# Stick-breaking heads: the sums over later keys as rounded products of a high and a low part

### Which function is being tuned?

```python
def stick_breaking_attention(q, k, v):
    ...
        strict = key_pos[None, :] < qpos[:, None]
        z = jnp.einsum("bqhd,bkhd->bhqk", qb, k, ...) * scale
        log_beta = jax.nn.log_sigmoid(z)
        log_one_minus = jnp.where(strict, jax.nn.log_sigmoid(-z), 0.0)
        log_stick = lax.cumsum(log_one_minus, axis=3, reverse=True) - log_one_minus
        a = jnp.where(strict, jnp.exp(log_beta + log_stick), 0.0)
        return jnp.einsum("bhqk,bkhd->bqhd", a.astype(v.dtype), v)
```

### Which lines change?

DVE now splits the masked logarithms of a head: a copy into `stick_c_high` (type fp32r) and a subtraction into `stick_c_low`, in the same step in which it masks them. TensorE makes four rounded products, the triangle and the block of ones with the high part and then with the low part, all summed in the same bank, in place of two f32 products. The triangle and the ones are copied once into fp32r tiles. `stick_c_high` lies where `stick_a` lies, and `stick_c_low` where `stick_c` lies. The function `split` is there already and is shown below the diff.

```diff
@@ tiles
+    SCH = at("stick_c_high", [P, 2, 384], F32R, placed["probs_first"])
+    SCL = at("stick_c_low", [P, 2, 384], F32R, placed["mixed_cols"])
+    LATER_R = at("later_rounded", [P, P], F32R, base + 205 * K1)
+    ONES_R = at("ones_rounded", [P, P], F32R, base + 205 * K1 + 512)
@@ TensorE
         def sb_sums(n):
 
-            pe.wait_ge(f_dve, 2 * n + 1)
+            pe.wait_ge(sums_rounded, 1)
+            pe.wait_ge(sb_low, n + 1)
             if n % 4 == 0:
                 pe.wait_ge(a_act, 8 * (n // 4) + 8)
-            c = SC[:, n % 2, :]
-            nc.tensor.matmul(BK[1][:, 0:384], const("later"), c, start=True, stop=False, skip_group_check=True)
-            nc.tensor.matmul(BK[1][:, P:TOK], const("ones"), c[:, TOK:384], start=False, stop=True,
-                             skip_group_check=True).then_inc(sb_summed, 1)
+            for part_, c in enumerate((SCH[:, n % 2, :], SCL[:, n % 2, :])):
+                nc.tensor.matmul(BK[1][:, 0:384], LATER_R[:, :], c, start=part_ == 0, stop=False, skip_group_check=True)
+                ins_ = nc.tensor.matmul(BK[1][:, P:TOK], ONES_R[:, :], c[:, TOK:384], start=False, stop=part_ == 1,
+                                        skip_group_check=True)
+            ins_.then_inc(sb_summed, 1)
@@ DVE
+        def sums_round():
+            steps.inc(V.tensor_copy(LATER_R[:, :], const("later")))
+            V.tensor_copy(ONES_R[:, :], const("ones")).then_inc(sums_rounded, 1)
+
@@ DVE, second_stage
                         V.tensor_tensor(diagonal(c), diagonal(c), const("strict").unsqueeze(1).to_broadcast([P, 2, P]),
                                         ALU.mult).then_inc(f_dve, 1)
+                        v.wait_ge(f_dve, 2 * n + 1)
+                        split(SCH[:, r, :], SCL[:, r, :], c, sb_low)
@@ DVE, beside the projections
+                if n == 3 and s == 2:
+                    sums_round()
```

More of the change, by code:

```diff
@@ L368, in build @@
     sb_abs, sb_act = sem("sb_abs"), sem("sb_act")
+    sb_low, sums_rounded = sem("sb_low"), sem("sums_rounded")
     x_rows = sem("x_rows")
```

### Where does the old version spend its time?

One profiled execution on the slowest core, in us unless ns is written; L12 is line 12 of the kernel. 1 busy time (PEld: TensorE's weight loads), 2 busy tenths in 40 slices (PEclk: granted clock), 3 DMA queues, 4 the chain that ended last, 5 costly groups with the idle time before them and its releaser, 6 DMA issues.

```text
span 2001.2 us, 31101 instructions
## 1 busy us (share of the span) xinstructions
PE 1989.1 (99%) x11977; PEld 1728.7 (86%) x11977; DVE 1314.0 (66%) x1926; ACT 977.3 (49%) x1439; POOL 72.8 (4%) x84
## 2 busy tenths in 40 slices
PE   9999999999999999999999999999999999999998
PEld 8998889988888888888999988888888888888887
DVE  6998877566666666578767756555555545555555
ACT  5654555354545454455456456544344434434443
POOL 2000122000000000100000001000000000000000
PEclk9999999999999999999999999999999999999999
DMA  9337568546464645756555555566666666666663
GB/s 293 96 133 264 167 202 260 160 136 187 126 194 129 188 144 167 247 154 197 166 168 155 155 168 190 177 188 191 197 189 189 191 192 189 189 197 181 195 192 107
DMA packets 203220, 360.75 MB, mean 180 GB/s; under 512 B 25392, under 2 KB 33936, under 8 KB 202448
## 3 DMA queue, kind: packets, MB, share of 16 engines
q1 hardware_dynamic: 200944, 351.82, 57.1%
q0 software_dynamic: 1664, 5.97, 0.9%
q10 hardware_dynamic: 480, 1.10, 0.1%
HBM read 355.96 MB, written 2.10 MB: 179 GB/s over the span
## 4 chain that ended last, share of the span: by engine, by line
PE 87%; DVE 7%; issue 1%; ACT 1%; POOL 0%; POOLq 0%; DVEq 0%; ACTq 0%
PE acc L533 36%; PE acc L537 9%; PE banks L567 9%; PE acc L567 9%; PE banks L533 8%; PE banks L570 4%; PE acc L570 4%; DVE w_high_low L1864 2%; PE banks L1013 1%; PE banks L986 1%; PE acc L585 1%; PE acc L607 1%; PE banks L999 1%; PE banks L1065 1%; PE banks L1089 0%
## 5 line engine op out<-in xcount | busy, mean ns | idle before, releaser
L1864 DVE TENSOR_TENSOR w_high_low<-raw,w_high_low 128x1024 fp32r<-128x1024 f32 x646 | 791.1, 1233 | 598.9 <-ACT w_high_low L1232 596.3
L1232 ACT ACTIVATE w_high_low<-raw 128x1024 fp32r<-128x1024 f32 x646 | 680.1, 1059 | 710.5 <-PE acc L533 293.4
L533 PE MATMUL acc<-w_high_low,x_high_low 128*128 128x512 f32 x1608 | 387.2, 396 | 0.4 <-DVE w_high_low L1864 0.4
L533 PEld LDWEIGHTS acc<-w_high_low,x_high_low 128*128 128x128 f32 x1608 | 299.4, 188 | 63.2 <-issue 0.8
L533 PE MATMUL acc<-w_high_low,h_high 128*128 128x512 f32 x1088 | 292.1, 390 | 0.2 <-DVE w_high_low L1864 0.2
L537 PE MATMUL acc<-x_high_low,w_high_low 128*128 128x256 f32 x2064 | 261.5, 285 | 0.0
L537 PEld LDWEIGHTS acc<-x_high_low,w_high_low 128*128 128x128 f32 x2064 | 251.7, 191 | 1.8
L567 PE MATMUL acc<-x_high_low,w_high_low 128*128 128x512 f32 x768 | 241.9, 396 | 0.4
L567 PE MATMUL banks<-x_high_low,w_high_low 128*128 128x512 f32 x768 | 241.2, 395 | 0.0
L533 PEld LDWEIGHTS acc<-w_high_low,h_high 128*128 128x128 f32 x1088 | 203.0, 188 | 41.9 <-issue 0.6
L570 PEld LDWEIGHTS banks<-x_high_low,w_high_low 128*128 128x128 f32 x768 | 144.3, 188 | 34.1
(11 more groups left out here) (393 smaller groups left out, 1655.3 us busy)
## 6 DMA issues: line engine op xcount, KB each, us to landing
raw<-in_b_w_in SPq DMA_DIRECT2D x128, 512.0 KB, 3.8
raw<-in_w_mlp_in SPq DMA_DIRECT2D x128, 512.0 KB, 3.7
raw<-in_w_mlp_out SPq DMA_DIRECT2D x128, 512.0 KB, 4.7
raw<-in_w_in SPq DMA_DIRECT2D x96, 512.0 KB, 3.7
raw<-in_kv_w SPq DMA_DIRECT2D x48, 512.0 KB, 4.2
raw<-in_a_w_in SPq DMA_DIRECT2D x32, 512.0 KB, 6.2
raw<-in_b_w_out SPq DMA_DIRECT2D x32, 512.0 KB, 4.6
raw<-in_w_out SPq DMA_DIRECT2D x32, 512.0 KB, 4.7
```

What stands on the lines that cost most here:

```text
L533: ins_ = nc.tensor.matmul(PAIRS[pair][:, t, :], xa[:, kt + j, t * P:(t + 1) * P], wa[:, k, j, :], start=first and n == 0, stop=last and n ...
L1232: nc.scalar.activation(WH[:, s % SPLIT, :, :], RAW[:, s, :, :], ACT.Copy).then_inc(hi_ready, ticks_since(base_, p))
L1864: V.tensor_tensor(WL[:, k, :, :], RAW[:, p % SLOTS, :, :], WH[:, k, :, :].bitcast(F32), ALU.subtract).then_inc(lo_ready, ticks_since(base_ ...
```

### How fast was the old version?

| | |
|---|---|
| time, median of 3 runs | 2002.69 us (2002.27 to 2003.2) |
| profiled execution, its time | 2003.04 us |
| its span in the trace | 2001.2 us |
| granted TensorE clock, mean | 0.999 |
| PE busy | 1989.1 us (99%) |
| PEld busy (weight loads, beside PE) | 1728.7 us (86%) |
| DVE busy | 1314.0 us (66%) |
| ACT busy | 977.3 us (49%) |
| POOL busy | 72.8 us (4%) |
| chain that ended last: PE, DVE, ACT | 87%, 7%, 1% |

### What happened to the run time?

Change in run time: +0.3%.

| | before | after |
|---|---|---|
| time, median of 7 runs each | 2002.69 us (2002.26 to 2003.2) | 2009.46 us (2007.2 to 2009.57) |
| ratio | | 1.003, 95% interval 1.0021 to 1.0039 |
| span of the profiled execution | 2001.2 us | 2007.7 us |
| granted TensorE clock, mean | 0.999 | 0.998 |
| PE busy | 1989.1 us | 1988.9 us |

The kernel became 6.8 us slower.

The account below looks back on a forecast made before the run. The prediction took TensorE, busy 99% of the span, to bound the kernel. 4.1 us lost in heads 4 to 7, less 0.2 and 0.8 won, gave +3.1 us; with a little off for slack, 2005.5 us, range 2002.8 to 2007.3.

Parts of the forecast that it names:

- TensorE's list gets shorter by 0.1 to 0.3 us a head: At each head's sums: four rounded products take 0.56 to 0.75 us instead of 0.87 for two f32 products.
- DVE's added work is 1.0 to 1.1 us a head: Ahead of each head's products: cast about 0.42 us, subtraction 0.554 us, plus the wait for the masked logarithms.
- Heads 4 to 7 lose 4 x 1.03 = 4.1 us, the last products win 0.2: At the last four heads' sums nothing hides the split, so each delays TensorE; only the last head's shorter products pay.
- In heads 0 to 3 the delay is hidden, and 0.8 us are won: In the first four heads, logarithms ready near 1041.5, products at 1045.6: slack hides the split, about 0.2 us won each.
- the sum: Whole kernel: 4.1 lost in heads 4 to 7, less 0.2 and 0.8 won, gives +3.1 us; unseen slack takes a little off.
- The 0.8 us won on TensorE come off the time: The 0.8 us saved in the first four heads was subtracted in full from the kernel's predicted loss.
- The chance given to a time slower by more than 0.2%: Whole kernel: 0.20, its strongest route ending at 2007.5 us; within 0.2% got 0.77, faster 0.03.
- late weights behind the heads: After the heads: late weight halves cost TensorE a further wait; with narrow products saving nothing, 2007.5 us.
- narrow products that save nothing: At the heads' sums: narrow rounded products save nothing; with the late weight halves this gives 2007.5 us.

### Why was the prediction wrong?

The forecast was 2005.5 us (2002.8 to 2007.3), no difference above 0.2%; measured were 2009.46 us against 2002.69.

The main cause of the measured 6.8 us: each head's split is some 0.98 us of new work (cast 0.36, subtraction 0.56, and the gaps) on DVE, and at two places TensorE takes up what DVE has just finished, with next to no slack. The first place is TensorE's sums over the logarithms in heads 4 to 7: they came 0.87 to 1.06 us later with each head, 3.93 in all, and with the change in those heads alone the kernel took 2006.56 us against 2002.83. The second lies beside the projections: TensorE turns (transposes) the output rows of head 2, which DVE has to norm first. The splits made these rows late by 1.35 us, and TensorE's idle time ahead of them was followed by a fall of its clock that cost another 1.42 us in the profiled execution; with the change in heads 0 to 3 alone the kernel took 2005.32 us against 2002.83.

Point by point:

- *TensorE's list gets shorter by 0.1 to 0.3 us a head.* Right, at the upper end: the sums of head 3 started 0.88 us earlier with three heads behind them, 0.29 us each, and the four products of head 6 held TensorE for 0.59 us against 0.87.
- *DVE's added work is 1.0 to 1.1 us a head.* Nearly right. From the start of the mask to the start of DVE's next work for the weights it went from 0.34 to 1.32 us in head 3, 0.98 more. The cast was put at 0.42 us by elements and took 0.36, while the subtraction, with as many elements, took 0.56. The Trainium skill, "VectorE: DVE Perf Modes", section "Mode 2×_2P — use both read ports for one tensor", says that an operation with one tensor source in SBUF can run at double rate in fp32 and one with two sources can't; this trace agrees: the cast took 0.36 us against 0.56 for the subtraction at 384 elements, and 0.28 against 0.42 at 256.
- *Heads 4 to 7 lose 4 x 1.03 = 4.1 us, the last products win 0.2.* Right: 3.93 and 0.20. The mask ended 0.17 us before TensorE took up the sums in the trace of before, and this small distance, not the share of busy time (DVE 66%), told that added DVE time would go straight into the span.
- *In heads 0 to 3 the delay is hidden, and 0.8 us are won.* This is the step that failed: in place of 0.8 us won, the trace shows 2.77 us lost there, 1.35 by late rows and 1.42 by the clock. That is nearly the whole miss, +3.1 us by the sum against +6.8 measured. It was argued from one consumer, the sums, which had some 4 us of slack in head 0 (1041.5 to 1045.6). But DVE works one list in order, and whatever stands behind the split is late too. The normed rows of head 2 stand behind the split of head 3, at the end of a stretch in which DVE has no idle time (weights, rotary work of the projections, rows), and TensorE already waited 0.27 us for them in the trace of before. That wait was the sign of no slack. With head 3 alone on the f32 products and unsplit, the rows were 0.42 us late, the clock did not fall in the trace, and the kernel took 2006.78 us, 2.7 us less than the change.
- *The 0.8 us won on TensorE come off the time.* They didn't. By the turn of head 2 TensorE was some 1.2 us ahead; since it then had to wait for rows that came 1.35 us late, the lead only made the wait 2.81 us in place of 0.27. Rounded products with no added DVE work, the low part left out, show how much of a lead such a place lets through: TensorE's list is shorter by about 0.55 us in each of eight heads, 4.4 in all, and the kernel took 2001.22 us against 2002.83, 1.6 us less, by an interval that includes no change. TensorE waited 1.4 us at the turn and 1.2 us at the sums; of the 2.2 us saved in heads 0 to 3 it kept 1.15, as DVE's work ahead of the rows began earlier by as much, and in heads 4 to 6 it kept next to nothing.
- *The clock was not in the sum.* After 2.81 us without a product TensorE ran at 0.50 of its clock for about 3 us, and twelve products took 4.28 us in place of 3.02. With the idle time filled by twelve products that serve nothing they took 3.02 us again, and the median went from 2009.46 to 2007.97 us. Waits of about 1 us at the sums, and one of 1.53 us at the turn with head 3 unsplit, were not followed by a fall. The Trainium skill, "TensorE: Matmul & The Clock Gate", section "What's actually happening", gives the clock two levels only, 1.2 and 2.4 GHz, and says of the time after a start that the number of products at the lower level differs from run to run of one kernel. The trace agrees with the levels, 0.50 and 1.00. With the change four runs of seven lay at 2009.5 us and had a mean granted clock of 0.998, the others lay up to 2.3 us lower and had 0.999; with the idle time filled none was above 2008.53, and all nine had 0.999. No trace shows one of the faster runs of the change: that the clock did not fall at this place in them is inferred from their times and this mean. Nor is a mean of 0.998 the change's alone: one of 31 runs of the kernel before had it, at 2005.68 us, and no trace shows why.

The chance given to a time slower by more than 0.2%, 0.20, rested on late weights behind the heads and on narrow products that save nothing. Neither happened: the loss was +6.50 us at the weights' product behind the last head and +6.5 us at the end of the span, and the narrow products saved 0.28 us a head. That the time came out slower is no credit to that chance.

### What carries over to other kernels?

Before work is added to an in-order engine, list all that stands behind it on that engine until its next idle time, and look up for each of them whether the bottleneck engine takes it up with no slack; a releaser with a wait of only 0.3 us in the list of waits was such a place here, and what was added ahead of it was lost. Time saved on the bottleneck engine ahead of such a place counts only as far as the other engine comes earlier too; the rest lengthens the wait there. And a wait can cost more than its length: behind the one of 2.81 us the clock fell, for another 1.42 us.

### What did the runs show of the hardware?

- Four rounded products of 384, 128, 384 and 128 columns held TensorE for 0.59 us where two f32 products, of 384 and 128 columns, held it for 0.87 us. Of the narrow ones, 128 columns wide, each gave way to the next after 0.06 us, though its record is 0.22 us long; a quarter of the 0.225 us between products of 512 columns is 0.056, so at this width the rounded type had no extra price here.
- An idle stretch of 2.81 us, in the trace of the change and in that of the change in heads 0 to 3 alone, was followed by about 3 us of work at half clock: twelve products took 4.28 and 4.58 us in place of 3.02. Waits of 0.8 to 1.25 us and one of 1.53 us were followed by no such fall.
